# Sparse sample attention on column halves: softmax over 128 rows read from PSUM, values as the moving operand, and the halves merged once at the end

**Profile.** The page is one execution under the profiler, slowest core; times in us unless marked ns, Lnnn a source line. Parts: engine busy times, 40 slices in busy tenths (PEclk is TensorE's granted clock), DMA queues, the critical chain, the costliest instruction groups (busy, mean ns, idle before and its releaser), DMA issues.

```text
span 2502.9 us, 28223 instructions
## 1 busy us (share of the span) xinstructions
PE 2309.5 (92%) x10244; PEld 1592.7 (64%) x10244; DVE 977.5 (39%) x1804; ACT 437.5 (17%) x918; POOL 281.2 (11%) x532
## 2 busy tenths in 40 slices
PE   6996899999799899899999898999988989899998
PEld 4764657766566557677667664676655755666766
DVE  2110347665776440211111113577567744312110
ACT  1000132103411331100010003211244013201000
POOL 3440000000012110000343000000000212000000
PEclk9998899999999788999999999999999988699999
DMA  5567407735955232334546733375578534133442
GB/s 167 161 193 209 128 35 250 246 115 192 336 170 187 71 98 68 101 103 135 142 141 206 225 93 106 126 247 192 180 227 274 185 101 130 40 101 101 134 118 72
DMA packets 318453, 382.02 MB, mean 153 GB/s; under 512 B 24413, under 2 KB 301478, under 8 KB 316778
## 3 DMA queue, kind: packets, MB, share of 16 engines
q1 hardware_dynamic: 292802, 257.12, 33.3%
q0 software_dynamic: 19712, 118.79, 13.8%
q10 hardware_dynamic: 5800, 4.30, 0.5%
HBM read 374.52 MB, written 92.91 MB: 187 GB/s over the span
## 4 chain that ended last, share of the span: by engine, by line
PE 84%; DMA 8%; DVE 5%; issue 2%; ACT 2%; SPq 0%; DVEq 0%; ACTq 0%
PE ps L683 50%; PE ps L734 13%; DMA area<-in_cache_a_kv 5%; PE ps L1026 4%; PE ps L1000 3%; PE ps L985 2%; DMA ring<-in_ffn_wd 2%; PE ps L840 1%; PE ps L776 1%; PE ps L786 1%; PE ps L871 1%; PE ps L1001 1%; PE ps L892 1%; DMA ring<-in_ffn_wg 1%; PE ps L746 1%
## 5 line engine op out<-in xcount | busy, mean ns | idle before, releaser
L683 PE MATMUL ps<-h,ring 128*128 128x320 f32 x3200 | 879.8, 438 | 16.9 <-issue 8.4
L683 PEld LDWEIGHTS ps<-h,ring 128*128 128x128 f32 x3200 | 615.0, 193 | 276.7 <-issue 25.4
L683 PE MATMUL ps<-area,ring 128*128 128x320 f32 x1280 | 348.2, 434 | 29.0 <-DMA ring<-in_ffn_wd 20.4
L683 PEld LDWEIGHTS ps<-area,ring 128*128 128x128 f32 x1280 | 243.7, 191 | 133.1 <-DMA ring<-in_ffn_wd 20.9
L734 PE MATMUL ps<-ring,h 128*128 128x256 f32 (+3 forms) x1440 | 318.6, 381 | 9.7 <-DVE h L1430 7.0
L734 PEld LDWEIGHTS ps<-ring,h 128*128 128x128 f32 (+1 forms) x1440 | 242.0, 176 | 80.7 <-issue 21.1
L1125 ACT ACTIVATE scratch<-ps 128x512 f32<-128x512 f32 (+4 forms) x288 | 160.6, 586 | 313.9 <-PE ps L985 147.0
L1440 DVE TENSOR_TENSOR silu<-ps,rs 128x320 f32<-128x320 f32 x64 | 31.5, 492 | 463.6 <-PE ps L683 463.6
L401 POOL DMA_DIRECT2D area<-in_cache_c_idx x256 | 138.0, 539 | 470.0 <-issue 450.8
L418 POOL DMA_DIRECT2D area<-in_cache_c_kv x176 | 96.5, 548 | 542.9 <-issue 542.9
L1561 DVE MAX8 best<-area 64x8 f32<-64x2112 f32 x64 | 150.4, 2350 | 6.0 <-DVE area L1563 5.2
(11 more groups left out here) (214 smaller groups left out, 1886.1 us busy)
## 6 DMA issues: line engine op xcount, KB each, us to landing
out_s_a_kv<-in_cache_a_kv POOLq DMA_DIRECT2D x64, 1020.0 KB, 9.0
ring<-in_w_in SPq DMA_DIRECT2D x80, 512.0 KB, 5.0
area<-in_cache_a_kv SPq DMA_DIRECT2D x72, 512.0 KB, 8.2
ring<-in_ffn_wg SPq DMA_DIRECT2D x64, 512.0 KB, 4.6
ring<-in_ffn_wu SPq DMA_DIRECT2D x64, 512.0 KB, 7.1
ring<-in_ffn_wd SPq DMA_DIRECT2D x64, 512.0 KB, 5.6
ring<-in_w_gate SPq DMA_DIRECT2D x48, 512.0 KB, 4.7
area<-in_cache_c_kv POOLq DMA_DIRECT2D x176, 128.0 KB, 3.0
```

Source lines behind the costliest of these rows:

```text
L683: last = mm(bank(b, T), w[:, j, c0:c0 + P], rhs[:, j, :], start=(j == 0), stop=(j == k - 1))
```

**Timings so far.**

- measured time, median of 3: 2496.85 us (2496.63 to 2513.01)
- span of the profiled execution: 2502.9 us
- TensorE busy: 2309.5 us, 92%
- VectorE busy: 977.5 us, 39%
- ScalarE busy: 437.5 us, 17%
- first and last score matmul of `c_sample` (L1000): 805.6 and 2161.4 us
- layer 1: first key transpose of `c_sample`, last value matmul start: 2031.5 and 2183.1 us
- granted TensorE clock, 2060 to 2090 us and 2150 to 2185 us: 0.73 and 0.65
- granted TensorE clock, 2010 to 2030 us (merge of branch B): 1.00

**Computes.**

```python
def sparse_attend(q, ks, vs, valid):          # ks, vs: the 256 picked keys and values
    bsz, nq, nh, dh = q.shape                 # 8 sequences, 8 tokens, 8 heads, 64
    g = nh // C_KV_HEADS
    qg = q.reshape(bsz, nq, C_KV_HEADS, g, dh)
    s = jnp.einsum('bqgrd,bqkgd->bqgrk', qg, ks).astype(jnp.float32) * (dh ** -0.5)
    p, _ = masked_softmax(s, valid[:, :, None, None, :])
    o = jnp.einsum('bqgrk,bqkgd->bqgrd', p.astype(vs.dtype), vs)
    return o.reshape(bsz, nq, nh * dh)
...
m = ga * (a_out @ wba) + gb * (b_out @ wbb) + gc * (c_out @ wbc)
return x + m @ wout
```

**Patch.** A sequence's keys are taken as two halves of 1,024. The scores of half 0 go to PSUM partitions 0 to 63 and those of half 1 to partitions 64 to 127, in two banks; 64 new keys stand behind half 1 or 0 in a third, and the other half of that third is hidden once. The maximum and the exponential are taken straight from PSUM over 128 rows by 1,088 columns, and no row is normalized per sequence. Probabilities are transposed in 8 blocks of 128x128 and one of 64x64; in the value product the probabilities are now the stationary operand (64 columns of them) and the value pages move (128 columns). Each sequence leaves a 128x128 block of rows; once per layer the two halves of all sequences are weighed by their maxima and sums and mixed by 8 matmuls. The key chunks are copied by ScalarE and VectorE in turn. The page numbers are read into registers ahead of the wait for a buffer. The merge's gate part is cut in three, with the mixing between.

```diff
+        cP, cPT, cPT_new = scratch[:, 2048:3136], scratch[:, 3136:4160], scratch[0:64, 4160:4224]
+        c_rows_of = [scratch[:, 4224 + P * b:4224 + P * (b + 1)] for b in range(NB)]
+        c_max_of, c_sum_of, c_bias = scratch[:, 5248:5256], scratch[:, 5256:5264], scratch[:, 5264:5266]
+        c_top, c_den, c_w, c_e = kT[0:NB, 0:64], kT[0:NB, 64:128], kT[0:NB, 128:256], kT[0:NB, 256:384]
+        c_mix = kT[:, 512:1024]
...
         def load_c_pages(eng, l, b, pages_of, sems):
 r = b % CBUFS
+found = [eng.value_load(pages[0:1, b * NPAGES + n:b * NPAGES + n + 1], min_val=0, max_val=NPOOL - 1)
+         for n in pages_of]
 if b >= CBUFS:
-    eng.wait_ge(sj_out.sem, sj_out.at(l, b - CBUFS + 1))
+    eng.wait_ge(c_out.sem, c_out.at(l, b - CBUFS + 1))
     alone(eng)
-for n in pages_of:
-    pg = eng.value_load(pages[0:1, b * NPAGES + n:b * NPAGES + n + 1], min_val=0, max_val=NPOOL - 1)
+for n, pg in zip(pages_of, found):
     eng.dma_start(cpage(r, n), a["cache_c_kv"][bass.ds(l, 1), bass.ds(pg, 1)].rearrange(
         "o q k s g d -> k (o q s g d)")).then_inc(sems[r].sem, 16)
...
+    def c_keys_turn(b):
+        if b < CBUFS:
+            pe.wait_ge(c_in_pool[b].sem, c_in_pool[b].at(l, 16 * NPAGES))
+            alone(pe)
+        else:
             half = 16 * NPAGES // 2 * (b // CBUFS)
             pe.wait_ge(c_in_pool[b % CBUFS].sem, c_in_pool[b % CBUFS].at(l, 16 * NPAGES + half))
             alone(pe)
+            pe.wait_ge(c_in_sp[b % CBUFS].sem, c_in_sp[b % CBUFS].at(l, half))
+            alone(pe)
+        for c in range(4):
+            n = 2 * b + c // 2
+            if n:
+                taken = c_kT_dve if c % 2 else c_kT_act
+                pe.wait_ge(taken.sem, taken.at(l, n))
+            for i in range(4):
+                last = tr(bank(4 + c % 2, P, at=i * P), cpage(b % CBUFS, 4 * c + i, 0, P), ident)
+            last.then_inc(c_kturned.sem, 1)
+    def c_sample():
+        def scores(b):
+            q = qC[:, b * 64:(b + 1) * 64]
+            at = CB["rows"][0] + b * 64
+            sel = cb[0:64, at:at + 64]
+            new = ps[0:64, 1024:1024 + NSAMP]
+            def to(c):
+                lo = (c // 2) * 64
+                return ps[lo:lo + 64, (c % 2) * 512:(c % 2) * 512 + 512]
+            pe.wait_ge(c_kT_act.sem, c_kT_act.at(l, 2 * (b + 1)))
+            pe.wait_ge(c_kT_dve.sem, c_kT_dve.at(l, 2 * (b + 1)))
+            if b:
+                pe.wait_ge(c_exp.sem, c_exp.at(l, b))
+                pe.wait_ge(c_pT_new.sem, c_pT_new.at(l, b))
+                alone(pe)
+            for c in (0, 2, 1, 3):
+                mm(to(c), q, kT[:, c * 512:(c + 1) * 512], start=True, stop=False)
+            mm(new, q, kcT[:, NPROMPT:T], start=True, stop=False)
+            for c in (0, 2, 1, 3):
+                mm(to(c), sel, outS[:, c * 512:(c + 1) * 512], start=False, stop=True)
+            mm(new, sel, outS[:, PAST:KEYS], start=False, stop=True).then_inc(c_scores.sem, 1)
+        def turn_probs(b):
+            pe.wait_ge(c_exp.sem, c_exp.at(l, b + 1))
+            if b:
+                pe.wait_ge(c_pT.sem, c_pT.at(l, 2 * b))
+            tr(bank(2, 64, 64, at=P), cP[0:64, 1024:1024 + NSAMP], ident[0:64, 0:64]).then_inc(c_turned_new.sem, 1)
+            for i in range(2):
                 for n in range(4):
+                    last = tr(bank(6 + i, P, at=n * P), cP[:, (4 * i + n) * P:(4 * i + n + 1) * P], ident)
+                last.then_inc(c_turned.sem, 1)
+        def values(b):
+            if b:
+                pe.wait_ge(c_taken.sem, c_taken.at(l, b))
+            for i in range(2):
+                pe.wait_ge(c_pT.sem, c_pT.at(l, 2 * b + i + 1))
+                for n in range(4 * i, 4 * i + 4):
+                    for half in range(2):
+                        mm(bank(3, P)[64 * half:64 * half + 64, :], cPT[:, n * P + 64 * half:n * P + 64 * half + 64],
+                           cpage(b % CBUFS, 8 * half + n, P), start=(n == 0), stop=(n == 7 and half == 1))
+            pe.wait_ge(c_pT_new.sem, c_pT_new.at(l, b + 1))
+            mm(bank(3, P, 64), cPT_new, vc3[0:64, 2, :], start=False, stop=True).then_inc(c_out.sem, 1)
+        pe.wait_ge(c_q.sem, c_q.at(l, 1))
+        alone(pe)
+        scores(0)
         for b in range(NB):
             if b + 1 < NB:
+                c_keys_turn(b + 1)
+            turn_probs(b)
+            if b + 1 < NB:
+                scores(b + 1)
+            values(b)
+        pe.wait_ge(c_stats.sem, c_stats.at(l, 1))
+        tr(bank(4, P, NB), c_max_of, ident)
+        tr(bank(4, P, NB, at=P), c_sum_of, ident).then_inc(c_apart.sem, 1)
+    def c_weights():
+        pe.wait_ge(c_share.sem, c_share.at(l, 1))
+        tr(bank(5, NB), c_e, ident[0:NB, 0:NB]).then_inc(c_shared.sem, 1)
+    def c_mix_rows():
+        pe.wait_ge(c_mixer.sem, c_mixer.at(l, 1))
+        for b in range(NB):
+            last = mm(bank(6, 64, at=b * 64), c_rows_of[b], c_mix[:, b * 64:(b + 1) * 64], start=True, stop=True)
+        last.then_inc(c_mixed.sem, 1)
...
     merge(2)
     merge(3)
-    pe.wait_ge(branch_taken.sem, branch_taken.at(l, 2 * KD))
+    c_keys_turn(0)
+    pe.wait_ge(c_hidden.sem, c_hidden.at(l, 1))
     pe.wait_ge(chosenS.sem, chosenS.at(l, 1))
     alone(pe)
     c_sample()
-    pe.wait_ge(sj_taken.sem, sj_taken.at(l, 5 * NB))
-    pe.wait_ge(sj_done.sem, sj_done.at(l, NB))
-    merge(4)
+    pe.wait_ge(c_taken.sem, c_taken.at(l, NB))
+    merge(4, 0, 2)
+    c_weights()
+    merge(4, 2, 3)
+    c_mix_rows()
+    merge(4, 3, KD)
+    pe.wait_ge(c_done.sem, c_done.at(l, 1))
     merge(5)
...
         def keys(b):
-            for c in range(4):
-                act.wait_ge(sj_kturned.sem, sj_kturned.at(l, c + 1 + 4 * b))
-                at = (c % 2) * 1024
-                copy(kT[:, at:at + 512], bank(4 + 2 * (c % 2))).then_inc(sj_kT.sem, 1)
+            for c in (0, 2):
+                act.wait_ge(c_kturned.sem, c_kturned.at(l, 4 * b + c + 1))
+                copy(kT[:, c * 512:(c + 1) * 512], bank(4)).then_inc(c_kT_act.sem, 1)
         keys(0)
         for b in range(NB):
-            lo = (b % 2) * 64
-            act.wait_ge(sj_max.sem, sj_max.at(l, b + 1))
-            fn(probs[lo:lo + 64, 0:2176], probs[lo:lo + 64, 0:2176], ACT.Exp, bias=small[lo:lo + 64, 0:1], scale=SCALE,
-               accum_out=small[lo:lo + 64, 2:3]).then_inc(sj_exp.sem, 1)
+            act.wait_ge(c_max.sem, c_max.at(l, b + 1))
+            fn(cP, ps[:, 0:1088], ACT.Exp, bias=c_bias[:, b % 2:b % 2 + 1], scale=SCALE,
+               accum_out=c_sum_of[:, b:b + 1]).then_inc(c_exp.sem, 1)
             if b + 1 < NB:
                 keys(b + 1)
-            act.wait_ge(sj_turned.sem, sj_turned.at(l, b + 1))
-            copy(pT[:, 0:17 * 64], ps[:, 2048:2048 + 17 * 64]).then_inc(sj_pT.sem, 1)
+            for i in range(2):
+                act.wait_ge(c_turned.sem, c_turned.at(l, 2 * b + i + 1))
+                copy(cPT[:, i * 512:(i + 1) * 512], bank(6 + i)).then_inc(c_pT.sem, 1)
+        act.wait_ge(c_weight.sem, c_weight.at(l, 1))
+        fn(c_w, c_w, ACT.Exp, scale=SCALE).then_inc(c_weighed.sem, 1)
...
+        def keys(b):
+            for c in (1, 3):
+                dve.wait_ge(c_kturned.sem, c_kturned.at(l, 4 * b + c + 1))
+                cp(kT[:, c * 512:(c + 1) * 512], bank(5)).then_inc(c_kT_dve.sem, 1)
         def scores(b):
+            dve.wait_ge(c_scores.sem, c_scores.at(l, b + 1))
+            step(red(c_max_of[:, b:b + 1], ps[:, 0:1088], AX.X, ALU.max))
+            ts(c_bias[:, b % 2:b % 2 + 1], c_max_of[:, b:b + 1], -SCALE, None, ALU.mult).then_inc(c_max.sem, 1)
+        def rows(b):
+            dve.wait_ge(c_out.sem, c_out.at(l, b + 1))
+            cp(c_rows_of[b], bank(3, P)).then_inc(c_taken.sem, 1)
+        nc.vector.memset(ps[64:128, 1024:1024 + NSAMP], HIDE).then_inc(c_hidden.sem, 1)
+        for hp in range(2):
+            lo = hp * 64
+            last = cp(qC[lo:lo + 64, :].rearrange("p (b g r t) -> p b g r t", b=NB, g=2, r=4)[:, :, hp, :, :],
+                      qcT3[lo:lo + 64, :, NPROMPT:T].rearrange("p r (b t) -> p b r t", b=NB))
+        last.then_inc(c_q.sem, 1)
+        keys(0)
         for b in range(NB):
+            scores(b)
+            if b:
+                rows(b - 1)
             if b + 1 < NB:
+                keys(b + 1)
+            dve.wait_ge(c_turned_new.sem, c_turned_new.at(l, b + 1))
+            cp(cPT_new, bank(2, 64, 64, at=P)).then_inc(c_pT_new.sem, 1)
+        dve.wait_ge(c_exp.sem, c_exp.at(l, NB))
+        rows(NB - 1)
+        alone(dve)
+        dve.sem_inc(c_stats.sem, 1)
+        parts = bank(4, P, NB).rearrange("p (c q) -> p c q", c=2)
+        dve.wait_ge(c_apart.sem, c_apart.at(l, 1))
+        step(red(c_top, parts.rearrange("p c q -> p q c"), AX.X, ALU.max))
+        w3, e3 = (v.rearrange("p (c q) -> p c q", c=2) for v in (c_w, c_e))
+        tt(w3, parts, c_top.unsqueeze(1).to_broadcast([NB, 2, 64]), ALU.subtract).then_inc(c_weight.sem, 1)
+        dve.wait_ge(c_weighed.sem, c_weighed.at(l, 1))
```

(86 more changed lines are left out.)

1 line of the change is left out of this document (removed).

**Outcome.** Faster: a run takes 5.2% less time than it did.

The kernel after the change takes 2377.25 us (median of four executions, 2365.37 to 5625.68) beside 2498.82 us for the kernel before. The execution of 5625.68 us took more than twice as long as any other of either kernel, is counted as slow, and is left out of the ratio, which is 0.9478 (95% interval 0.9421 to 0.9534). Taken on 2498.82 us that is 2368 us, 131 us less; 2368 is the figure that the experiments are compared with. (Put on the same footing by its ratio, an experiment's distance from 2368 can come out up to 5 us otherwise.) The profiled execution took 2366.12 us, its span is 2364.5 us.

The account below looks back on a forecast made before the run. TensorE was taken to bound the sparse sample stage: 9 + 80 + 4 = 93 us instead of 153, a gain of 60 us per layer, 120 in all. Predicted 2380 us, range 2350 to 2420.

Parts of the forecast that it names:

- TensorE sets the time in this stage: Sparse sample attention: one sequence takes 17.4 us, with TensorE busy in nearly all of it.
- Scores fall from 6 to 3 us by overlap: Score matmuls of a sequence: two column halves overlap as in the dilated attention, about 6 us falling to about 3.
- Values fall from 5 to 6.5 us to 2.2, because weight loads of 128 columns served only 64 moving columns: Value product of a sequence: 5 to 6.5 us falling to about 2.2 by overlap on column halves.
- the sum: Stage of about 9 + 80 + 4 = 93 us against 153 us before, gaining 60 us per layer, 120 in all.
- A sequence of 10 us, a stage of 93 us, 120 us in all: Sequence of 9 us, taken as 10 with waits for copies; stage about 93 us; gain 60 us per layer.
- The 13 us for beginning and end: The 9 and 4 us standing beside 80 us in the stage's sum of about 93 us.
- The softmax hides behind values and key transposes: Softmax of a sequence, without normalizing: about 3 us, hidden behind TensorE's values and key transposes.
- The merging of halves hides behind the gate matmuls: Mixing the two key halves of the sequences: hidden behind the gate matmuls, no time added to the stage.
- The loads might bound: Page loads may bound next: 16 pages of 128 KB with 3 us to landing need 8 to 10 us.
- a period held at 13 us: Case of loads holding each sequence's period at 13 us: gain falls to about 75 us.
- The strongest way to a slower result, a period of 20 us by waits in turn: Every value or key step waits in turn for copies and pages: period 20 us, kernel about 2515 us.

**Why the prediction was right, and what it had for the wrong reason.**

**The outcome.** The change took 131 us off 2499 us. The sparse sample attention, one stage in each of the two layers, became 136 us shorter in the profiles, and the main cause is TensorE's time in it, in two parts. First, the two halves of the keys run on different column halves of TensorE's array at the same time; this is 62 of the 74 us by which TensorE's work at full clock fell (207 to 133 us). With the matmuls of both halves put on one column half, shapes and counts kept, a sequence took TensorE 3.9 us more, 62 us in 16 sequences, and the changed kernel took 2410.3 us instead of 2368. That is 42 us more and not 62, since waits for pages and slow clock shrank in return. Second, TensorE's clock no longer halves in every sequence, which is worth 54 us as an estimate from the granted clock of the stages (0.76 and 0.77 before, 0.96 and 0.90 after). In the kernel before, a wait of 1.2 us for the copied probabilities was followed in each sequence by some 6.7 us at a granted clock of 0.50. With that copy alone cut in two pieces the kernel before took 2442.0 us, 58 us less; by the same estimate some 41 us of it are the clock and 14 us the waits. The remaining 21 us of the stages are 8 us less standing still and some 13 us of other work, and no run of its own shows them. Rows bear on both. The stage is filled sooner: from the first key transpose to where TensorE goes on after the first softmax it took 14.2 us before (2031.5 to 2045.7) and takes 11.9 us now (1959.3 to 1971.2). And the kernel before set a bf16 mask behind each float32 score, 1.33 us a chunk, while four scores and then four masks on one column half took 3.48 and 0.89 us, 1 us a sequence or 15 us in all less. What was not tried is the changed kernel with its probabilities copied in one piece again; that the copy in two pieces is what keeps its clock up is carried over from the kernel before.

**TensorE sets the time in this stage: right.** It was taken as busy nearly all of 17.4 us a sequence. It was, for 16.3 us; but part of its being busy was the slow clock, so busy time and work are not the same there.

**Scores fall from 6 to 3 us by overlap: right.** They take 2.55 us with their masks, taken by starts (1.76 us for the scores of cached keys, 0.21 for the new ones, 0.58 for the masks). The forecast had been read from the dilated attention, where column strips overlap; the three "matmuls" of 0.63 us there are three records, one and a half float32 matmuls, and the row bears the overlap even so. On one column half the same matmuls took 4.7 us.

**Values fall from 5 to 6.5 us to 2.2, because weight loads of 128 columns served only 64 moving columns: right size, wrong reason.** The value product of 32 records over the cached keys now takes 1.97 us. But with the value pages stationary again and everything else as after the change, it took 4.0 us at full clock, and with the value pages moving but both halves on one column half 3.7 us. So the orientation alone is worth 0.3 us; what it brings is that 64 stationary columns leave room for the other half. Of the old 4.8 to 7.1 us all above 3.8 to 4.0 us was the clock. Weight loads can have set that remainder, as 2,048 moving columns took no less than 4,096 now take on one half; but turning the operands doubled the moving columns, so it gave nothing back by itself. The step that failed is the reading of 5 to 6.5 us as a price of weight loads, without a look at the granted clock beside it, which was 0.50 for most of that stretch.

**The clock: left out of the sum.** A duration of 5.19 us for the values stood there as a fixed price. The same matmuls took 7.09 us in the last sequence and 3.79 us with the copy in two pieces. At 3.4 us in a sequence of the kernel before, and more in the last one, this term is some 64 us in both layers, of which 54 were gained. The sum came out near the result all the same, and that is luck: it took the time before as measured, 153 us a stage with the slow clock in it, and built the time after from durations at full clock, so that the gain in clock was counted without being named. Had the clock stayed as low in the changed kernel, its stages would have been longer than the sum, and nothing in the forecast excluded it.

**A sequence of 10 us, a stage of 93 us, 120 us in all: nearly right.** The stage takes 82.1 and 86.8 us. From one value product to the next it is 8.5 us where TensorE does not wait for pages, and 9.8 to 12.2 us where it does; from the end of the first value product to the end of the last, seven sequences take 62.4 us in layer 0 and 64.4 us in layer 1, 8.9 and 9.2 us each. This is the term that was mis-sized: 10 us instead of 9.06 makes 7.5 us of the 8.6 us that a stage was put too long. The 13 us for beginning and end came out at about 12.

**The softmax hides behind values and key transposes: right.** Only the first sequence shows it (2.33 us of standing still), and the granted clock is 0.50 after it: in layer 1 the key transposes that follow take 1.97 us for eight where 1.09 is usual.

**The merging of halves hides behind the gate matmuls: right.** The transposing and mixing matmuls stand in the gate matmuls with no wait (the first two, ahead of the gate matmuls, wait 0.3 to 0.7 us), and the chain on VectorE is over at 2048.8 us, 6 us before TensorE takes its result at 2054.9. For TensorE itself, which sets the time, these matmuls are 2.1 us more in each layer, a term that the sum did not have.

**The loads might bound: right in kind, and smaller.** The named case, a period held at 13 us, did not come. TensorE waits for pages ahead of three sequences in each layer, 1.3 to 2.5 us each, some 6 us a layer. Reading the page numbers ahead of the wait is what kept this small: with the reads put back behind the wait GpSimd issues a page every 1.16 us instead of 0.59, the waits grow to 28.5 us in all from 12.3, and the kernel took 2391.6 us, 23 us more. In the kernel before, a load had the 17.4 us of a sequence, and its list of waits names none of TensorE for pages in this stage.

**The strongest way to a slower result, a period of 20 us by waits in turn: did not come.** Its 2515 us don't follow from its own terms either: eight sequences of 20 us and 13 us for beginning and end make a stage of 173 us, 20 us more than before in each layer and some 2540 us in all. The largest wait in a steady sequence other than for pages is 0.25 us for a copy of keys.

**What to carry to other kernels.**

Look at the granted clock of the very stretch before a duration is used as a price: a short wait repeated in each pass can cost several times its length (here 1.2 us of wait and, with the slow clock after it, 3.6 us a sequence), and cutting the copy that it waits for in two brought nearly half of what the rewrite of the stage brought (58 of 131 us). When a stationary operand fills only half of the columns, give the other half of the work the other columns; that both halves were used mattered, and the order within a few matmuls hardly did. When the compute of a stage is halved, time its loads again by the cycle from a buffer's release to its next use, and move everything that needs no buffer, such as reading addresses, ahead of the wait.

**What the runs showed of the hardware that was not expected.**

- A wait of 1.2 us was followed by half clock: 1.00 till 2096, then 0.60, 0.50, 0.50, although TensorE was busy again from 2094.3 us. With the wait cut to 0.1 us at the same place the clock stayed at 1.00 in 12 of 16 sequences. It fell without such a wait in two: in the one that begins at 2110.7 us of that kernel, 17 small transposes, 0.1 us of standing still and 1.2 us of values came before the fall to 0.50, and no wait above 0.3 us for over 90 us. And waits of 1.3 to 2.5 us for pages were followed by full clock in part of the cases (the transposes after 1991.72 us ran at full speed; those after 2011.30 and 2031.47 us took 3.6 and 3.3 us for 16 instead of 2.4). So the length of one wait alone does not decide, and these runs do not settle what does.
- Overlap did not need neighbours on different column halves. Four score records of one half ahead of four of the other took 1.94 us, as in alternation, and on one half alone 3.65 us. With eight value records of one half ahead of eight of the other it was partly lost (2.57 us beside 1.97 and 3.71). The Trainium skill (TensorE: Matmul & The Clock Gate, Part 3) lets matmuls on different tiles run at the same time and also says that they start and end strictly in program order; read as the start and end of the work in the array, the second does not go with the unchanged time here, and the measurement decides. The profile does not name the half of a record, so the order itself is inferred from the times.
- In the kernel before, where a float32 matmul of 512 columns and its bf16 mask alternate, it took 1.00 us from the first to the start of the mask and 0.33 us on to the next matmul, 5.3 us for four chunks. The same eight matmuls on one column half took 4.4 us when grouped. No run changed this order alone.
